# Block 3 of the mixing stage in another order, and small table operations spread over four FFN units

**Trace summary.** How to read it: one execution, slowest core, us unless ns; L and a number is a source line. 1 busy time by engine, 2 the same in 40 slices (tenths; PEclk the granted TensorE clock), 3 DMA queues, 4 the chain that set the end, 5 groups by cost and what they waited for, 6 DMA issues and landing times.

```text
span 2245.8 us, 33883 instructions; the slowest of 8 cores (2227.9 to 2245.8 us)
## 1 busy us (share of the span) xinstructions
PE 1850.3 (82%) x10878; PEld 1018.8 (45%) x10878; DVE 1208.2 (54%) x2249; ACT 694.2 (31%) x1185; POOL 699.5 (31%) x959
## 2 busy tenths in 40 slices
PE   0358788877666889999998788888776789999998
PEld 0144344444542445555555344444454245555554
DVE  2948485855532456573444868685553244444444
ACT  1224444443223211111224545444422321111111
POOL 2700414150222236743332040415022223333332
PEclk9758899998888999999999799999888899999999
DMA  8433744343350215644312243433335022211214
GB/s 207 131 76 76 177 133 132 96 113 92 91 107 25 38 20 75 95 77 78 54 38 67 66 131 103 140 97 107 101 92 104 8 38 37 35 35 34 33 37 155
DMA packets 82890, 188.19 MB, mean 84 GB/s; under 512 B 32544, under 2 KB 35360, under 8 KB 82528
## 3 DMA queue, kind: packets, MB, share of 16 engines
q0 software_dynamic: 43568, 143.85, 29.1%
q1 hardware_dynamic: 39152, 42.18, 6.1%
HBM read 214.96 MB, written 36.73 MB: 112 GB/s over the span
## 4 chain that ended last, share of the span: by engine, by line
PE 61%; DVE 16%; issue 7%; ACT 6%; DMA 4%; POOL 2%; SPq 2%; POOLq 1%; DVEq 0%; ACTq 0%
PE PS L628 54%; DVE a_R L1311 2%; DVE a_Ma L1311 2%; DVE b_XN L1314 1%; DVE XN L1314 1%; DMA ident<-c_ident 1%; ACT SQ L1019 1%; DMA a_UY<-a_UP 1%; PE PS L638 1%; POOLq L490 1%; POOL a_GA L1965 1%; PE PS L737 1%; DVE a_Xc L1514 1%; ACT a_Xc L1013 1%; DVE a_Mb L1311 1%
## 5 line engine op out<-in xcount | busy, mean ns | idle before, releaser
L1311 DVE TENSOR_TENSOR X<-X,PS 128x512 f32<-128x512 f32 (+2 forms) x720 | 425.0, 594 | 488.0 <-PE PS L628 479.0
L628 PE MATMUL PS<-XN,wr 128*128 128x512 bf16 (+2 forms) x2512 | 515.6, 362 | 101.5 <-DVE XN L1314 35.9
L628 PE MATMUL PS<-b_H,wr 128*128 128x512 bf16 (+1 forms) x2560 | 485.1, 348 | 38.1 <-DVE X L1311 36.4
L1985 POOL TENSOR_TENSOR b_H<-b_R 128x512 bf16<-128x512 bf16 (+1 forms) x320 | 293.3, 920 | 637.7 <-ACT b_R L1253 636.6
L1253 ACT ACTIVATE b_R<-PS 128x512 bf16<-128x512 f32 (+1 forms) x320 | 167.2, 523 | 798.0 <-PE PS L628 778.2
L628 PEld LDWEIGHTS PS<-XN,wr 128*128 128x128 bf16 x2512 | 249.9, 101 | 332.3 <-issue 127.1
L628 PE MATMUL PS<-b_XN,wr 128*128 128x288 bf16 (+1 forms) x2048 | 362.4, 335 | 14.7 <-DVE b_XN L1314 14.7
L628 PEld LDWEIGHTS PS<-b_H,wr 128*128 128x128 bf16 x2560 | 249.9, 99 | 260.3 <-issue 59.8
L628 PEld LDWEIGHTS PS<-b_XN,wr 128*128 128x128 bf16 x2048 | 201.4, 98 | 167.1 <-issue 21.3
L1874 POOL DMA_DIRECT2D wr<-wab x154 | 83.2, 542 | 505.9 <-PE PS L628 420.7
L628 PE MATMUL PS<-a_GA,wr 128*128 128x512 bf16 (+2 forms) x640 | 132.2, 360 | 4.6 <-POOL a_GA L1965 4.6
(11 more groups left out here) (206 smaller groups left out, 1894.5 us busy)
## 6 DMA issues: line engine op xcount, KB each, us to landing
wr<-wab POOLq DMA_DIRECT2D x154, 512.0 KB, 4.2
wr<-wf POOLq DMA_DIRECT2D x64, 512.0 KB, 7.2
wr<-wa POOLq DMA_DIRECT2D x22, 512.0 KB, 9.5
wab<-wr SPq DMA_DIRECT2D x22, 512.0 KB, 8.9
wab<-wa POOLq DMA_DIRECT2D x22, 512.0 KB, 6.7
yt<-X SPq DMA_DIRECT2D x3, 2048.0 KB, 7.7
X<-xt SPq DMA_DIRECT2D x2, 2048.0 KB, 19.4
X<-xt SPq DMA_DIRECT2D x1, 2304.0 KB, 30.4
```

Source lines behind the costliest of these rows:

```text
L628: mm = pe.matmul(out, lhsT=lh, rhs=rh, start=(i == 0), stop=(i == m))
L1311: return dve.tensor_tensor(out=out, in0=a, in1=b, op=o)
L1985: pool.tensor_tensor(out=B["H%d" % (x % 2)][:, j, 0:wd], in0=R[:, 0:wd], in1=R[:, 0:wd], op=ALU.mult).then_inc(hf_done, 1)
```

**Starting point.**

| | us |
|---|---|
| median of 3 runs (lowest, highest) | 2245.98 (2244.58, 2248.62) |
| span of the profiled execution, slowest core (core 5) | 2245.8 |
| spans of the 8 cores | 2227.9 to 2245.8 |
| TensorE busy, mean granted clock | 1850.3 (82%), 0.923 |
| DVE busy | 1208.2 (54%) |
| ACT busy | 694.2 (31%) |
| POOL busy | 699.5 (31%) |

**Reference program.**

```
mixed = sigmoid(g_attn) * (attn @ w_attn_o) + sigmoid(g_ssm) * (ssm @ w_ssm_o)
x = x + mixed @ w_out
x = x + relu(RMSNorm(x) @ w_up)^2 @ w_down
```

**Patch.** Block 3 of both layers. DVE does the three operations of the sample denominators ahead of the two gelu heads; it casts the old state right after the last writing of `H`, ahead of `mixa(3)`, and does head 3 ahead of `mixa(6)` and `mixa(7)`. TensorE does `ssm_y(3)` behind `ao` tile 4. SP and POOL issue the large transfers of the turned output after four outputs, then wait for the fifth and issue the small ones.

FFN of layer 0. `tables_angles` gets more yields; its second part is spread over units 6, 7, 8 (two pieces) and 9, and `tables_b` moves to units 10 to 17.

```diff
@@ SP
-                    w.wait_ge(yg_done, n.up("yg", 5 if b == 3 else 4))
+                    w.wait_ge(yg_done, n.up("yg", 4))
                     if b > 0:
                         w.wait_ge(mm_done, NUM[l, b - 1, "so", 7, 0])
                     for i in range(2):
                         for d in range(4):
                             sp.dma_start(out=UY[32 * i:32 * i + 32, :, 128 * d:128 * d + 128],
                                          in_=UP[32 * d:32 * d + 32, i::4, 0:128]).then_inc(yg_in, 16)
-                            if b == 3:
+                    if b == 3:
+                        w.wait_ge(yg_done, n.up("yg"))
+                        for i in range(2):
+                            for d in range(4):
                                 sp.dma_start(out=UY[32 * i:32 * i + 32, :, 512 + 16 * d:528 + 16 * d],
                                              in_=UP[32 * d:32 * d + 32, i::4, 128:144]).then_inc(yg_in, 16)
@@ POOL: the same for i in range(2, 4), with yg_in2
...
@@ TensorE, behind each ao tile
+                    if b == 3 and i == 4:
+                        ssm_y(3)
...
                 else:
-                    ssm_y(3)
                     ssm_sample()
@@ DVE, tables_angles
                 S_(P4s, P4s, 2.0, ALU.mult, ("P4", l))
+                yield
                 T_(MAG4, MG, MG, ALU.mult)
...
                     T_(AP[1, k], AP[1, k], T2_, ALU.add)
+                    yield
@@ DVE, block
                 step(l, b, 1, 7)
-                if b == 3:
-                    w.wait_ge(vf_out, 32 * (l + 1))
-                gelu_head(l, 0)
-                gelu_head(l, 1)
                 if b == 3:
...
                     tt(R2[:, :, 512:576], dv(PSUM[:, 4, 0:256]), dv(DR), ALU.mult).then_inc(sat_done, 1)
+                if b == 3:
+                    w.wait_ge(vf_out, 32 * (l + 1))
+                gelu_head(l, 0)
+                gelu_head(l, 1)
...
                 step(l, b, 3, 2)
+                if b == 3:
+                    w.wait_ge(st_got, 16 * (l + 1))
+                    w.wait_ge(h_done, 4 * (g + 1))
+                    dve.tensor_copy(out=H0b, in_=H0).then_inc(h0b_done, 1)
                 mixa(3)
                 gelu_head(l, 2)
                 mixa(4)
                 mixa(5)
+                if b == 3:
+                    gelu_head(l, 3)
                 mixa(6)
                 mixa(7)
-                gelu_head(l, 3)
+                if b < 3:
+                    gelu_head(l, 3)
                 gelu_tail(2)
                 carry(g)
                 gelu_tail(3)
                 if b == 3:
-                    w.wait_ge(st_got, 16 * (l + 1))
-                    dve.tensor_copy(out=H0b, in_=H0).then_inc(h0b_done, 1)
                     gelu_head(l, 3, True)
@@ DVE, next_tables
-                    if x == 6:
+                    if 6 <= x < 10:
                         next(work["angles"])
-                    if x == 7:
+                    if x == 8:
+                        next(work["angles"])
+                    if x == 10:
                         work["b"] = tables_b(l)
-                    if 7 <= x < 15:
+                    if 10 <= x < 18:
                         next(work["b"])
```

More of the change, by code:

```diff
@@ L1948, in block @@
                                        in_=UP[32 * d:32 * d + 32, i::4, 0:128]).then_inc(yg_in2, 16)
-                        if b == 3:
+                if b == 3:
+                    w.wait_ge(yg_done, n.up("yg"))
+                    for i in range(2, 4):
+                        for d in range(4):
                             pool.dma_start(out=UY[32 * i:32 * i + 32, :, 512 + 16 * d:528 + 16 * d],
```

**After the run.** The kernel now needs 1.7% less time.

The changed kernel takes 2208.68 us (median of 4 runs, 2206.09 to 2215.16); the kernel before takes 2247.30 beside it (4 runs, 2244.58 to 2249.26). The ratio is 0.9828, with a 95% interval of 0.981 to 0.9846: 38.6 us less. Forecast were 2210 and 36.2. The profiled execution spans 2207.5 us; its slowest core is core 6, where it was core 5 before.

What follows compares the result with a forecast made beforehand. TensorE's waits on DVE in block 3 and the first FFN, and the turned output's issues and landing, bound it. Layer 0 13.0, layer 1 12.4 and FFN 10.8 sum to 36.2 us off 2245.98: 2210 us, 8-in-10 range 2199 to 2220.

Steps and rivals of the forecast that it cites:

- The holes: TensorE's waits before block 3's third gate tile, with the slow restart: 8.20 us saved in layer 0, 7.57 in layer 1.
- DVE's room of 0.9 us: After the denominators move, DVE is free at 556.9, ACT's gelu ends at 557.86, so the whole 8.20 us is kept.
- The turned output: Block 3, last output to last landing: large transfers issue before the sample output, everything 4.8 us sooner per layer.
- rival (c): Early turned-output start worth nothing, because the sample output comes late: 9.6 us go, 2219.4 us; chance 0.05.
- The landing: Last small transfer of the turned output before the GLU product: taken to stay at 7 us, between ends 1.8 and 7.1.
- Rival (a): Small transfers at the end escape the weight loads, landing in 1.8 us instead of 7: 2199.4 us; chance 0.13.
- Most of them do: Argument for the fast landing: most small transfers escape the weight loads, median 3.5 us.
- The sentence on POOL's weights: POOL issues them at about 599.4 instead of 604.15, as far from the large tiles that read them as before.
- The FFN: Layer 0's FFN: spreading DVE's table operations removes a 9.64 us TensorE wait and 1.2 us behind it, 10.8 us.
- The restart: First FFN, 20 matmuls behind the 9.64 us hole: 5.80 us before, 4.6 after, 1.2 us gained.
- Rival (b): FFN or chain gives part back, through stalls behind spread tables or slower POOL products: 2215 to 2218 us; chance 0.14.
- Rival (d): TensorE's clock drops to 1.2 GHz near three close waits until block 3 ends: 39 us per layer, 2288 us; chance 0.02.

Runs made afterwards that it cites:

- held loads: Changed kernel, but in block 3 POOL waits for both halves of the turned output before issuing the last gate and the output weights; ratio to the kernel before 0.9789.
- third queue: Changed kernel with those weights held, the state's carry behind the sample output, and ACT issuing 4 of SP's 8 small transfers; ratio to the kernel before 0.9807.
- all additions: Changed kernel with weights held, carry behind the sample output, ACT issuing 4 small transfers, and the last mix product behind the sample head; ratio to kernel before 0.9758.
- the three parts alone: Kernel before with only the denominators moved: 0.993; only the FFN tables spread: 0.9951; only cast, head 3, last state product and split of turned output: 0.9963.
- the undone split: Changed kernel with all 16 turned-output issues of SP and POOL each behind one wait for all five outputs, large and small in turn; ratio to kernel before 0.9852.

**Why the prediction was right, and what it missed.**

**The holes.** Denominators 8.20 and 7.57 us forecast, 8.8 and 7.7 measured by that part alone. DVE's room of 0.9 us up to the gelu was 0.67.

**The turned output.** 4.8 us per layer forecast, 5.2 and 4.3 measured by that part alone. The interval between prompt and sample output was to be 3.3 us and is 2.9. In the profile of the changed kernel neither SP nor POOL waits for the fifth output, so rival (c) did not happen. SP's first issue was forecast at 581.9 in layer 0 and the GLU products at 601.4 and 1644.6; on the slowest core they are at 582.64, 600.29 and 1643.82. In layer 0 two deviations go against each other: the issue is 0.7 us late, but SP's 16 issues take 9.8 us from first to last, where on core 5 of the kernel before, from which the forecast was shifted, they took 12.0 (the other cores there 9.9 to 10.9).

**The landing.** Taken as 7 us; 7.50 and 7.42 on the slowest core, but 5.4 in the median over all, as 5.6 before. The term was read from the slowest core; since the landing stayed what it was, its size does not enter the gain. The reason given was that SP's last issue and POOL's first load keep their distance. On the slowest core they don't quite (2.8 us before, 0.6 after), but the loads still go out ahead of it, and that decides: with the loads held it is 1.8. By the Trainium skill (DMA: Bandwidth & Descriptors, Queues, rings and completion order) a semaphore write lands only after every earlier write of that DMA engine, also those of other queues; the trace agrees, with 1.8 us without and up to 7.5 with three loads of 512 KB on another queue. No run separates that order of writes from the transfers simply sharing the DMA engines. The fixed cost of about 2 us, which the prediction took from the Trainium skill (DMA: Bandwidth & Descriptors, Anatomy of one DMA), stands there for transfers that GpSimd issues; SP's last one takes 1.77 to 1.86 us with no load ahead of it. Rival (a), 2199.4 us, did not happen in this change. "Most of them do" was no argument for it: a median of 3.5 us says that half of SP's small transfers took that long or longer. The kernel with held loads comes to its time (0.9789 of 2247.30, 2199.9), but by another sum: not 5.2 us per layer from the landing, but 3.7 and 3.4, and some 2 us in both layers together from the faster GLU matmuls.

**What the prediction missed** is a step to which it gave no price: sample products 4.4 us sooner, and the gate tiles behind them too. TensorE had idle time there anyway, and the sooner it is through, the sooner the three loads are free to go out beside the last transfer. With the cast left late S0 is 1.4 us shorter, and 32 GLU matmuls 2.2 in each layer, in the one execution at hand. The sentence on POOL's weights looked only at the tiles that read them, not at what lands beside them. In the sum this is hidden, since the landing of before had these loads beside it too.

**The FFN.** 10.8 us forecast, 11.7 measured. The restart was sized small: 1.2 us were taken for the 20 matmuls behind the hole, 5.80 against 4.6; they take 5.80 to 6.23 on the cores of before and 4.48 at the full rate, so 1.3 to 1.75. That leaves 0.3 to 0.7 us of the 11.7 without a place; F alone differs by 3 us between cores. The pieces cost 0.38 us per operation, not 0.32; unit 7 was the tight one, as said: 3.84 us against a room of 3.3, so DVE is late by half a microsecond there, which TensorE's banks cover. Rival (b) is out: no wait on DVE or POOL came with the spread tables. POOL did pay, but little: its 18 products of 128x512 take 22.8 us in all instead of 21.9 (those of CM<-H 1.45 each, before 1.36), where the rival had up to 6.3, and nothing waits for them.

**Rival (d)**, TensorE at a low clock up to the end of the block, did not happen in the changed kernel: 96 gate matmuls take 12.08 us.

**What to carry to other kernels.**

When the last small transfer of a stage lands late, look at what other queues have issued just ahead of it: bulk loads that are not needed yet can wait until it has landed. An engine made faster off the critical path frees its buffers sooner, and the loads into them may then run beside the transfer that everybody waits for. A long piece of small operations on an engine that must free banks costs what it has beyond the banks' worth of work; cut it to that size, one piece behind each unit.

**What the runs showed of the hardware that was not expected.**

**Idle time is paid twice.** The first 32 GLU matmuls take 4.08 us behind 1.87 us of idle time (third queue, core 5), 5.75 behind 3.03 (held loads, core 0) and 6.59 behind 8.73 (changed kernel, core 6). The windows of the changed kernel, from the wait on:

```profile
592.00:600.00 8.00, 0.00 (x0) 0.00 (x0) 0.00 (x0) 0.18 (x1) 1.46 (x3) 0.70 0.65 187
600.00:606.00 6.00, 5.71 (x27) 3.66 (x28) 1.50 (x7) 2.48 (x5) 0.00 (x0) 0.55 0.17 62
```

The column before the last two is the granted clock: 0.55 while the first GLU matmuls run, close to the 1.2 GHz level. So a shorter landing saves up to 2.5 us more behind the wait.

**Some cores keep a middle clock.** With the third queue core 6 had a granted clock of 0.81 all through the gate tiles, core 5 of the same profile 1.00:

```profile
580.00:592.00 12.00, 12.00 (x83) 8.70 (x80) 5.74 (x22) 5.35 (x12) 8.71 (x16) 0.81 0.38 75
592.00:600.00 8.00, 6.03 (x41) 4.17 (x40) 2.84 (x13) 4.53 (x9) 1.62 (x3) 0.81 0.55 197
```

0.81 lies between TensorE's two levels of 1.2 and 2.4 GHz. The 48 matmuls of core 6 take 7.25 us instead of 6.04, and the spans of cores 6 and 7 were 2216.7 and 2217.5 us where the other six lay between 2179.5 and 2193.0. The profile of the changed kernel has it too, on cores 2 and 3 in layer 1; core 2:

```profile
1592.00:1630.00 38.00, 36.18 (x326) 26.98 (x323) 28.41 (x77) 12.31 (x26) 11.89 (x22) 0.81 0.36 90
```

It comes in pairs of neighbouring cores. With one exception (layer 1 with all additions, where it comes over 100 us later) it sets in within 3 us of the start of the third gate tile, the one whose hole the change removed. It comes and goes for some 160 us, so F holds it too where it came in layer 0. The profile of the kernel before has none of it, nor have those of the three parts alone and of the undone split. But these four experiments ran on another chip than the later ones, and single runs of the kernel before have cores with as low a mean (2252.3 us at 0.912). So it isn't shown that the denser block brings it about; the place at which it sets in speaks for it.
